# Layer 0's attention: exponentials over two score tiles at once, V's products one pair behind

**Trace summary.** How to read it: one execution, slowest core, us unless ns; L and a number is a source line. 1 busy time by engine, 2 the same in 40 slices (tenths; PEclk the granted TensorE clock), 3 DMA queues, 4 the chain that set the end, 5 groups by cost and what they waited for, 6 DMA issues and landing times.

```text
span 4096.8 us, 84071 instructions; the slowest of 8 cores (4088.2 to 4096.8 us)
## 1 busy us (share of the span) xinstructions
PE 3964.9 (97%) x29920; PEld 2209.4 (54%) x29920; DVE 1682.7 (41%) x2941; ACT 2119.3 (52%) x3986; POOL 202.8 (5%) x386
## 2 busy tenths in 40 slices
PE   6999999999999999999999999999999999999998
PEld 3555444447666674444456544444576767644443
DVE  4543513236555445232255343231465554451323
ACT  3799312117788895312139982121377888831111
POOL 0000000010000000000000000000100000000000
PEclk9999999999999999999999999999999999999999
DMA  5100345541100003468460004444310000034654
GB/s 125 24 12 12 53 72 82 74 69 17 19 15 10 15 12 73 73 99 174 71 136 17 12 13 76 69 83 72 56 20 10 15 9 15 12 57 68 105 93 91
DMA packets 78017, 218.20 MB, mean 53 GB/s; under 512 B 8840, under 2 KB 8840, under 8 KB 77360
## 3 DMA queue, kind: packets, MB, share of 16 engines
q0 software_dynamic: 54144, 168.49, 26.9%
q1 hardware_dynamic: 23472, 44.34, 3.8%
HBM read 364.47 MB, written 16.78 MB: 93 GB/s over the span
## 4 chain that ended last, share of the span: by engine, by line
PE 90%; DVE 5%; ACT 3%; issue 2%; DMA 0%; DVEq 0%; ACTq 0%; SPq 0%; POOL 0%; POOLq 0%
PE ps L1019 29%; PE ps L1044 14%; PE ps L1133 6%; PE ps L932 6%; PE ps L1065 5%; PE ps L943 4%; PE ps L1090 3%; PE ps L1092 3%; PE ps L1071 3%; PE ps L1144 2%; PE ps L983 2%; PE ps L1191 2%; PE ps L772 1%; PE ps L809 1%; DVE sb L1450 1%
## 5 line engine op out<-in xcount | busy, mean ns | idle before, releaser
L1019 PE MATMUL ps<-sb 128*128 128x512 bf16 x5632 | 1223.4, 379 | 0.0
L1397 ACT ACTIVATE sb<-ps 128x512 bf16<-128x512 f32 x1760 | 918.5, 616 | 155.8 <-PE ps L1092 54.4
L1019 PEld LDWEIGHTS ps<-sb 128*128 128x128 bf16 x5632 | 550.9, 98 | 663.0 <-issue 1.1
L1310 ACT ACTIVATE sb<-ps 128x512 f32<-128x512 f32 x352 | 210.2, 597 | 922.5 <-PE ps L1019 922.3
L1643 DVE TENSOR_TENSOR sb<-sb,ps 128x512 bf16<-128x512 f32 x352 | 242.0, 688 | 903.7 <-PE ps L1019 866.3
L1044 PE MATMUL ps<-sb 128*128 128x512 bf16 x2816 | 610.0, 379 | 1.0 <-DVE sb L1614 1.0
L1133 PE MATMUL ps<-sb 128*128 128x129 bf16 x5280 | 587.9, 219 | 0.3 <-ACT sb L1397 0.2
L1133 PEld LDWEIGHTS ps<-sb 128*128 128x128 bf16 x5280 | 435.4, 97 | 188.7 <-issue 0.6
L1291 ACT ACTIVATE sb<-ps 128x512 bf16<-128x512 f32 x1024 | 516.5, 634 | 23.5 <-PE ps L932 18.8
L1614 DVE TENSOR_TENSOR sb<-sb,ps 128x512 f32<-128x512 f32 x448 | 306.6, 685 | 536.4 <-PE ps L1044 338.2
L1044 PEld LDWEIGHTS ps<-sb 128*128 128x128 bf16 x2816 | 275.4, 98 | 333.2 <-issue 1.9
(11 more groups left out here) (109 smaller groups left out, 3593.3 us busy)
## 6 DMA issues: line engine op xcount, KB each, us to landing
sb<-wflat POOLq DMA_DIRECT2D x218, 512.0 KB, 6.2
sb<-wflat POOLq DMA_DIRECT2D x128, 352.0 KB, 5.2
sb<-xT SPq DMA_DIRECT2D x96, 256.0 KB, 10.1
outT<-sb SPq DMA_DIRECT2D x64, 256.0 KB, 6.0
sb<-wflat POOLq DMA_DIRECT2D x20, 256.0 KB, 5.6
sb<-cflat SPq DMA_DIRECT2D x2, 1024.0 KB, 9.6
sb<-cflat POOLq DMA_DIRECT2D x2, 640.0 KB, 12.6
sb<-wflat POOLq DMA_DIRECT2D x2, 384.0 KB, 8.3
```

The source lines that it names most:

```text
L1019: ins = pe.e.matmul(k.PS(b), w[:, which * 1024 + kc * 128: which * 1024 + (kc + 1) * 128], k.HNap(kc, tc * 512, (tc + 1) * 512), start=kc ...
L1397: act.e.activation(out=k.pt1[:, i * 512:(i + 1) * 512], in_=k.PS(k.banks.of[key]), func=AF.Exp, scale=1.0).then_inc(k.p_ready.h, k.p_ready ...
```

**Old kernel.**

| | us |
|---|---|
| time before, median of 3 (lowest 4096.24) | 4096.47 |
| profiled execution, time | 4098.33 |
| its span (slowest core) | 4096.8 |
| layer 0 attention, first sequence: first scores to last V products | 135.0 to 405.3 |
| in 300 to 350: PE busy / ACT busy / DVE busy | 50.00 / 48.16 / 17.73 |
| in 300 to 350: exponentials (ACT instructions) | 96 |
| all exponentials of layer 0 (x1024), ScalarE busy | 516.5 |
| all score matmuls of layer 0 (x1024), PE busy | 364.6 |
| all V products of layer 0 (x4096), PE busy | 290.6 |

**Reference program.**

```
q = (rmsnorm(c_q) @ w_uq)          # per head 64 plain + 32 rotated columns
kv = (rmsnorm(c_kv) @ w_ukv)       # per head 64 key + 64 value columns
k = concat([k_nope, rope(k_r)]);  q = concat([q_nope, rope(q_rope)])
s = einsum('bqhd,bkhd->bhqk', qblk, k) * 96 ** -0.5
p = softmax(s)
o = einsum('bhqk,bkhd->bqhd', p, v)
out = concat([pooling_mixer, o]) @ w_out
```

**Patch.** Score tiles are handled in pairs. The two score matmuls of a pair go into two neighbouring PSUM banks (0 and 1, or 2 and 3), one exponential of 1024 columns reads both, and V's eight products of a pair are issued one pair behind the scores. There are two buffers of a pair of probability tiles, as many bytes as before. One side unit may follow each pair. The keys of two 512-column blocks are projected into the two column halves (output partitions 0 to 63 and 64 to 127) of one bank, so a head has six projection units (two of paired keys, four of queries) and not eight.

```diff
--- before.py
+++ after.py
@@ -349,15 +349,15 @@
     for tc in range(4):
         for i in range(4):
             yield "v", tc * 4 + i
-            if i % 2 == 1:
-                yield "qk", tc * 2 + i // 2
+            if tc * 4 + i in (1, 4, 6, 9, 12, 15):
+                yield "qk", (1, 4, 6, 9, 12, 15).index(tc * 4 + i)
 
 
 DEPTH = 3
 
 
 TLAG0 = 6
-SPACING0 = 2
+DEPTH0 = 1
 
 
 def attn0_order():
@@ -368,33 +368,29 @@
     n = 8 * 64
     due = []
     for h in range(1, 8):
-        due += [((h - 1) * 64 + 2 + u * 7, "qk", (h, u)) for u in range(8)]
+        due += [((h - 1) * 64 + 2 + u * 9, "qk", (h, u)) for u in range(6)]
     for i in range(16):
         due += [(3 + 12 * i, "band", i), (11 + 12 * i, "lin", i)]
     due += [(60 + i * 55 // 4, "out", i) for i in range(32)]
     due.sort(key=lambda d: d[0])
     trs = []
-    last = -SPACING0
-    for t in range(n + DEPTH):
+    for t in range(0, n + 2 * DEPTH0, 2):
         if t < n:
             h, x = divmod(t, 64)
             while x == 0 and any(d[1] == "qk" and d[2][0] == h for d in due):
                 yield due.pop(0)[1:]
-            yield "scores", (h, x, tiles[x])
-        if t >= DEPTH:
-            h, x = divmod(t - DEPTH, 64)
-            yield "pv", (h, x, tiles[x])
-            if tiles[x][4]:
+            yield "scores", (h, x, tiles[x:x + 2])
+        if t >= 2 * DEPTH0:
+            h, x = divmod(t - 2 * DEPTH0, 64)
+            yield "pv", (h, x, tiles[x:x + 2])
+            if tiles[x + 1][4]:
                 yield "end", (h, tiles[x][0])
                 if h % 2 == 1:
                     trs.append((t + TLAG0, (h, tiles[x][0])))
-        if t - last >= SPACING0:
-            if trs and trs[0][0] <= t:
-                yield "tr", trs.pop(0)[1]
-                last = t
-            elif due and due[0][0] <= t:
-                yield due.pop(0)[1:]
-                last = t
+        if trs and trs[0][0] <= t:
+            yield "tr", trs.pop(0)[1]
+        elif due and due[0][0] <= t:
+            yield due.pop(0)[1:]
     while due:
         yield due.pop(0)[1:]
 
@@ -622,7 +618,7 @@
         qh1 = sp.at(off, S, BF16)
         self.qh = [qh0, qh1]
         self.tmp = put(2 * 512, F32)
-        self.pt0 = put(4 * 512, BF16)
+        self.pt0 = [put(2 * 512, BF16) for _ in range(2)]
         self.ost = put(16 * 128, BF16)
         self.vt = put(16 * 8 * 65, BF16)
         self.utm = put(16 * 512, BF16)
@@ -884,22 +880,26 @@
 
 def pe_qk0(pe, k, s, h, u, w, group):
 
-    tc, what = divmod(u, 2)
+
     c0 = (h % 4) * 384
-    if what == 0:
+    if u % 3 == 0:
+        key = (s, "k0pair", h, u // 3)
+        b = bank(pe, k, group, key, k.dve_out)
+        for kc in range(2):
+            for i in range(2):
+                tc = u // 3 * 2 + i
+                pe.wait_ge(k.dve_out, (s, "ckv", kc, tc))
+                ins = pe.e.matmul(k.PS(b, 0, 512, i * 64, i * 64 + 64), w[:, c0 + 256 + kc * 64: c0 + 256 + (kc + 1) * 64],
+                                  k.ckvn[:, kc * S + tc * 512: kc * S + (tc + 1) * 512], start=kc == 0, stop=kc == 1,
+                                  skip_group_check=True)
+    else:
+        tc = u // 3 * 2 + u % 3 - 1
         key = (s, "q0", h, tc)
         b = bank(pe, k, group, key, k.dve_out)
         for kc in range(2):
             pe.wait_ge(k.dve_out, (s, "cq", kc, tc))
             ins = pe.e.matmul(k.PS(b), w[:, c0 + kc * 128: c0 + (kc + 1) * 128],
                               k.cqn[:, kc * S + tc * 512: kc * S + (tc + 1) * 512], start=kc == 0, stop=kc == 1)
-    else:
-        key = (s, "k0", h, tc)
-        b = bank(pe, k, group, key, k.dve_out)
-        for kc in range(2):
-            pe.wait_ge(k.dve_out, (s, "ckv", kc, tc))
-            ins = pe.e.matmul(k.PS(b, 0, 512, 0, 64), w[:, c0 + 256 + kc * 64: c0 + 256 + (kc + 1) * 64],
-                              k.ckvn[:, kc * S + tc * 512: kc * S + (tc + 1) * 512], start=kc == 0, stop=kc == 1)
     ins.then_inc(k.bank_full.h, k.bank_full.mark(key))
 
 
@@ -919,31 +919,34 @@
 
 
 def pe_attn0(pe, k, s, W, w, wkey):
-    k.banks.groups.update({"s": [0, 1, 2, 3], "acc": [4, 5], "side": [6, 7]})
-    slot = 0
+    k.banks.groups.update({"sa": [0, 2], "sb": [1, 3], "acc": [4, 5], "side": [6, 7]})
+    pair = 0
     for what, x in attn0_order():
         if what == "scores":
-            h, i, (c, j, m, first, final) = x
-            key = (s, "p0", h, i)
-            b = bank(pe, k, "s", key, k.p_ready)
+
+            h, i, two = x
             pe.wait_ge(k.dve_out, (s, "krdone", 1))
-            pe.wait_ge(k.dve_out, (s, "k0", h, j // 4))
-            pe.wait_ge(k.dve_out, (s, "q0", h, c))
-            pe.e.matmul(k.PS(b), k.kh[h % 2][:, j * 128:(j + 1) * 128], k.qh[h % 2][:, c * 512:(c + 1) * 512],
-                        start=True, stop=True).then_inc(k.scores_full.h, k.scores_full.mark(key))
+            for i2, (group, (c, j, m, first, final)) in enumerate(zip(("sa", "sb"), two)):
+                b = bank(pe, k, group, (s, "p0", h, i + i2), k.p_ready)
+                pe.wait_ge(k.dve_out, (s, "k0", h, j // 4))
+                pe.wait_ge(k.dve_out, (s, "q0", h, c))
+                ins = pe.e.matmul(k.PS(b), k.kh[h % 2][:, j * 128:(j + 1) * 128], k.qh[h % 2][:, c * 512:(c + 1) * 512],
+                                  start=True, stop=True)
+            ins.then_inc(k.scores_full.h, k.scores_full.mark((s, "p0", h, i + 1)))
         elif what == "pv":
-            h, i, (c, j, m, first, final) = x
-            if first:
-                ab = bank(pe, k, "acc", (s, "acc0", h, c), k.dve_out)
-            pe.wait_ge(k.p_ready, (s, "p0", h, i))
-            pe.wait_ge(k.act_out, (s, "v", j))
-            pa = k.pt0[:, (slot % 4) * 512:(slot % 4 + 1) * 512]
-            slot += 1
-            for qb in range(4):
-                ins = pe.e.matmul(k.PS(ab, qb * 65, (qb + 1) * 65), pa[:, qb * 128:(qb + 1) * 128],
-                                  k.vt[:, j * 520 + h * 65: j * 520 + h * 65 + 65], start=first and qb == 0, stop=final,
-                                  skip_group_check=True)
-            ins.then_inc(k.pv_done.h, k.pv_done.mark((s, "p0", h, i)))
+            h, i, two = x
+            if two[0][3]:
+                ab = bank(pe, k, "acc", (s, "acc0", h, two[0][0]), k.dve_out)
+            pe.wait_ge(k.p_ready, (s, "p0", h, i + 1))
+            for i2, (c, j, m, first, final) in enumerate(two):
+                pe.wait_ge(k.act_out, (s, "v", j))
+                pa = k.pt0[pair % 2][:, i2 * 512:(i2 + 1) * 512]
+                for qb in range(4):
+                    ins = pe.e.matmul(k.PS(ab, qb * 65, (qb + 1) * 65), pa[:, qb * 128:(qb + 1) * 128],
+                                      k.vt[:, j * 520 + h * 65: j * 520 + h * 65 + 65], start=first and qb == 0, stop=final,
+                                      skip_group_check=True)
+            pair += 1
+            ins.then_inc(k.pv_done.h, k.pv_done.mark((s, "p0", h, i + 1)))
         elif what == "qk":
             h, u = x
             if h == 4 and u == 0:
@@ -1277,19 +1280,22 @@
 
 
 def act_attn0(act, k, s):
-    slot = 0
+    pair = 0
     prev = {}
     for what, x in attn0_order():
         if what == "scores":
-            key = (s, "p0", x[0], x[1])
-            i = slot % 4
-            slot += 1
-            if i in prev:
-                act.wait_ge(k.pv_done, prev[i])
-            prev[i] = key
+            h, i, two = x
+            key = (s, "p0", h, i + 1)
+            dst = pair % 2
+            pair += 1
+            if dst in prev:
+                act.wait_ge(k.pv_done, prev[dst])
+            prev[dst] = key
             act.wait_ge(k.scores_full, key)
-            act.e.activation(out=k.pt0[:, i * 512:(i + 1) * 512], in_=k.PS(k.banks.of[key]), func=AF.Exp,
-                             scale=96 ** -0.5).then_inc(k.p_ready.h, k.p_ready.mark(key))
+            b = k.banks.of[(s, "p0", h, i)]
+            act.e.activation(out=k.pt0[dst], in_=k.ps[:, b * 512:(b + 2) * 512], func=AF.Exp,
+                             scale=96 ** -0.5).then_inc(k.p_ready.h, k.p_ready.mark((s, "p0", h, i)))
+            k.p_ready.also(key)
 
 
 def act_ffn(act, k, s, l):
@@ -1530,20 +1536,23 @@
 
 
 def dve_qk0(dve, k, s, h, u):
-    tc, what = divmod(u, 2)
-    cols = slice(tc * 512, (tc + 1) * 512)
     if h >= 2:
         dve.wait_ge(k.scores_full, (s, "p0", h - 2, 63))
-    if what == 0:
-
+    if u % 3 == 0:
+        key = (s, "k0pair", h, u // 3)
+        dve.wait_ge(k.bank_full, key)
+        for i in range(2):
+            tc = u // 3 * 2 + i
+            dve.e.tensor_copy(out=k.kh[h % 2][0:64, tc * 512:(tc + 1) * 512], in_=k.PS(k.banks.of[key], 0, 512, i * 64, i * 64 + 64)).then_inc(
+                k.dve_out.h, k.dve_out.mark((s, "k0", h, tc)))
+        k.dve_out.also(key)
+    else:
+
+        tc = u // 3 * 2 + u % 3 - 1
+        cols = slice(tc * 512, (tc + 1) * 512)
         key = (s, "q0", h, tc)
         dve.wait_ge(k.bank_full, key)
```

(5 more changed lines are left out.)

**Estimate beforehand.** A loop over two pairs between ScalarE and TensorE was to bound layer 0's attention: 273 us plus showing side work, about 314 a stage, 43 more; two stages add 86, giving 4183 us, range 4110 to 4240.

**Effect.** The kernel now needs 2.5% more time.

| | before | after |
|---|---|---|
| time, median of three, us | 4096.47 | 4200.47 |
| profiled execution: span of the slowest core, us | 4096.8 | 4198.6 |
| attention stage, first sequence: first scores to last V products | 135.0 to 405.3 (270.3) | 135.6 to 455.4 (319.8) |
| the same, second sequence | 2150.9 to 2421.5 (270.6) | 2202.9 to 2522.7 (319.8) |

The ratio of the times is 1.0253, 95% interval 1.023 to 1.0277: slower. The granted TensorE clock is all but the same in both profiles (0.994 and 0.993 on the slowest core), and the two attention stages together are 98.7 us longer, of 101.8 us in the span.

The account below looks back on a forecast made before the run.

Parts of the forecast that it names:

- The bare loop: Layer 0 attention, without side work: exponential, V's products, next scores and back take 2.13 us for two pairs, 273 us a stage.
- The wide exponential: ScalarE in layer 0's attention: 1024 columns last 1.06 us, 0.93 apart; left alone, 18 us a stage saved.
- its cost a column: ScalarE: 0.84 ns a column, from a 4-column operation of 206 ns and a 512-column exponential of 634.
- The side work: Query, key, pooling and output matmuls between V's products and next scores: 40 to 45 of about 67 us a stage show.
- Before, the lead of three tiles hid it: Layer 0 attention of the kernel before: scores three tiles ahead hid the side work, about 67 us of columns a stage.
- the other side: Counter-case: side work nearly hidden, paired key halves run at once, ScalarE's 0.93 us a pair decides: 4060 us; no separate chance.

**Why the prediction was right, and where its account of the kernel before was wrong.**

The prediction was 4183 us with a range of 4110 to 4240; the change gave 4200.5, slower by 2.5%. The direction, the place and the mechanism were right, one size was low and one statement on the kernel before was wrong. The two sizes that make up a stage missed in opposite ways, the loop without side work 4 us too long (273 against 269) and the side work 10 us too short (41 against 51), so that 314 us against 320 looks a little better than its parts.

**The main cause.** After the change the next pair's scores stand behind V's products and the side unit in TensorE's program, V's products wait for the exponential one pair earlier, and the exponential waits for both score tiles of its pair. That closes a loop over two pairs of 2.10 us, longer than ScalarE's own 1.84, and longer still with a side unit in it. ScalarE's idle time before the exponentials rose from 23.5 to 132.7 us, 125.8 of it ended by a score matmul, and the two attention stages grew from 270 to 320 us each: 98.7 of the 101.8 us by which the whole span grew. Putting V's products one pair further behind, with a third buffer, gave 4104.8 us, with the same wide exponentials; moving only the side units from behind V's products to ahead of them gave 4145.6 us.

**The bare loop: right.** The prediction put the loop without side work (exponential, V's products, the next scores and back) at 2.13 us for two pairs. The trace shows exponentials starting at 445.61, 447.71 and 449.82: 2.10 us, 269 us a stage where 273 was predicted. The exponential was put at 1.06 us and lasts 1.02; the rest of the loop was put at 1.07 and takes 1.08. ScalarE's own pace for the single tiles is 0.494 us (measured with the output units cut in the kernel before), 253 us for 512, so the bare loop costs about 16 us a stage, an estimate that takes every pair at the loop's pace.

**The wide exponential: right, its cost a column with some luck.** The forecast was 1.06 us long and 0.93 apart, from 0.84 ns a column. It measured 1.02 and 0.92. The 634 ns from which that cost a column was worked out is a mean over exponentials that mostly follow each other without a gap; in the new order with two narrow ones, one lasts 598. From 598 and the 4-column operation the same sum gives 0.77 ns and an exponential of 0.99 us, while 512 more columns in fact took (1024 - 598) / 512 = 0.83. The 0.84 came out so near because the long 634 made up for a 4-column operation of another kind that took longer than the line through 598 and 1024 would give it. With two narrow exponentials in the new order the kernel took 4216.3 us, so joining them is worth about 16 us in all; it is a gain that the loop uses up. The Trainium skill, ScalarE: Activation LUTs, section "What ACT_TABLE_LOAD costs", gives 186 ns plus 0.833 ns a column for an activation with immediate scale and bias, and an overlap of about 93 ns back to back. That would be 1.04 us and 0.95 apart as an estimate for 1024 columns; the trace agrees within 0.03.

**The side work: mechanism right, size low.** The step said that 40 to 45 us of about 67 us of side columns would show in a stage. What the stage has above the bare loop is 319.8 - 268.8 = 51 us. Cutting 20.6 us of output columns from a stage of the changed kernel gave back 18.8, so 91% of that kind shows, where the prediction had 60 to 67% for all. The other kinds come nearer to that: of the 51 us some 26 lie at the pairs whose scores stand behind an output unit, which leaves 25 for about 34 us of other columns (both by the starts of the exponentials). The 67 us themselves were those of the kernel before; with two key matmuls running at once the changed kernel has about 62. I had counted on the slack between ScalarE's pace and the loop (2.10 - 1.84 us) and on neighbouring side units covering each other; for the long output units little of that is there: ScalarE stands idle for 1.02 us behind one of them.

**"Before, the lead of three tiles hid it": wrong.** The prediction held that in the kernel before, with scores three tiles ahead, side work cost nothing. With the output units cut to one matmul of four, the kernel before gave back 14.2 of 20.6 us a stage, and its time fell from 4098.5 to about 4071 us. The gaps behind output units in the timeline of before (0.45 us at 301.37, 0.22 at 321.75) were the sign. By a sum of rows, not by a run of its own: three score tiles in hand are 3 x 0.494 = 1.48 us for ScalarE. From the end of an exponential 0.14 us pass to V's products, 0.12 go to these, 0.86 to an output unit, and 0.48 from the start of the scores behind it to the exponential that reads them: 1.60 us, so ScalarE runs dry for 0.12. Thirteen of the 32 gaps behind output units in the first stage are 0.13 to 0.14 us; ten are 0.45 to 0.46, and each of those has a key or band unit two tiles ahead of the output unit. ScalarE's idle time, 23.5 us in both stages, understates the loss, of which the cut alone gave back 27: an exponential behind a gap also loses the overlap with the one ahead of it, and 598 ns for one alone stand against 494 from one to the next. About 17 of the 270 us of a stage before lay above ScalarE's pace, mostly behind side units. The prediction wasn't hurt by it, because it took the stage's measured 270 us as its base and not a computed one. The loss then divides into 16 us a stage for the bare loop and 51 - 17 = 34 for side work. That they add up to the measured 50 is no check, as all three are differences of the same stage times; the checks are the two runs with V's products or the side units moved.

**The key units in column halves.** The prediction kept them out of its sum, as a part of the other side. In the trace four matmuls of 64 output columns (L892) last 0.62 us together, as two did in the kernel before, so the halves do run at once. The line of the kernel before:

```profile
310.68 0.62 PE L901 MATMUL ps<-sb 128*64 128x512 bf16 x2
```

With the keys projected as before, one block of 512 a unit, the changed kernel took about 10 us longer (median of the cores at full clock 4207.6 against 4197.0). The Trainium skill, TensorE: Matmul & The Clock Gate, section "Why this matters for your kernels", advises for matmuls with few output partitions to put each output at a start partition of its own, so that they run in different column groups at once, and the trace agrees. It is a real gain of the change, a tenth of what the change as a whole lost.

What stays open: with V's products two pairs behind, a stage still took 272 us, 34 above its 0.93 us a pair, and the kernel stayed 7 us slower than before. The trace puts these 34 us behind side units, 18 of them behind output units. The lines point at the score banks, freed by the pair, as the reason that TensorE can't be further ahead, but no run gave it more banks.

**What to carry to other kernels.**

Before making an instruction wider, write down the loop that its buffers close, in time and not in steps: the wide instruction, what waits for it, what stands behind that in the other engine's program, and back. Here the bytes of buffers stayed the same, but a lag of one pair let nothing overlap but one exponential. Put filler work where an in-order engine waits anyway (here between scores and V's products: 55 us for four lines of code moved up), and check whether it was hidden at all by leaving most of it out once: here 27 us came back from a kernel that was held to hide it.

**What the runs showed of the hardware beyond what was expected.**

Two neighbouring PSUM banks can be read by one activation of 1024 columns without a penalty: 1020 to 1026 ns in all 512, and 0.92 us from one to the next, against 0.494 for one of 512. From the end of an exponential to the weight load that waits for it 0.11 to 0.12 us pass, and 0.10 from the end of a matmul to the exponential that reads it. These two hops are 0.22 of the 1.08 us from the end of one exponential (446.63) to the start of the one that waits for it (447.71), and nothing is done for this pair in them, though ScalarE works on the other pair's exponential during the first.
